# Cached keys of the sample streams: transposed by DMA, not by TensorE and VectorE

**Trace summary.** The page is one execution under the profiler, slowest core; times in us unless marked ns, Lnnn a source line. Parts: engine busy times, 40 slices in busy tenths (PEclk is TensorE's granted clock), DMA queues, the critical chain, the costliest instruction groups (busy, mean ns, idle before and its releaser), DMA issues.

```text
span 2094.1 us, 45630 instructions; the slowest of 8 cores (2086.3 to 2094.1 us)
## 1 busy us (share of the span) xinstructions
PE 2005.8 (96%) x16910; PEld 1109.8 (53%) x16910; DVE 1011.0 (48%) x1889; ACT 1177.4 (56%) x2250; POOL 212.7 (10%) x295
## 2 busy tenths in 40 slices
PE   4999999999999999998898999999999999999998
PEld 2666666665666566665455444444444444444444
DVE  3666666665556646666454533333332423332322
ACT  3677777668888898887788432323232323232322
POOL 3232222321011101100000000000000000000000
PEclk9999999999999999999999999999999999999999
DMA  9633333325355555631449724040504050313111
GB/s 290 178 108 109 102 102 102 110 89 122 72 102 102 114 102 114 108 73 62 118 112 185 149 74 102 16 126 16 126 2 119 21 118 24 87 55 86 51 39 46
DMA packets 138740, 200.70 MB, mean 96 GB/s; under 512 B 76896, under 2 KB 97696, under 8 KB 137632
## 3 DMA queue, kind: packets, MB, share of 16 engines
q1 hardware_dynamic: 97680, 162.13, 25.7%
q0 software_dynamic: 40848, 35.66, 12.4%
HBM read 164.39 MB, written 60.49 MB: 107 GB/s over the span
## 4 chain that ended last, share of the span: by engine, by line
PE 88%; DVE 4%; ACT 3%; issue 2%; DMA 2%; SPq 1%; DVEq 0%; ACTq 0%
PE ps L989 22%; PE ps L976 21%; PE ps L963 12%; PE ps L785 10%; PE ps L1007 7%; PE ps L776 5%; PE ps L878 5%; DMA s_S32s<-sg 2%; ACT s_PT L1036 2%; PE ps L1012 1%; PE ps L912 1%; DVE s_accS L1494 1%; PE ps L757 1%; PE ps L889 1%; PE ps L868 0%
## 5 line engine op out<-in xcount | busy, mean ns | idle before, releaser
L1036 ACT ACTIVATE s_PT<-ps,s_k_btab 128x1024 bf16<-128x1024 f32 (+1 forms) x544 | 568.3, 1085 | 97.1 <-PE ps L1007 77.4
L976 PE MATMUL ps<-s_fT,s_Wup 128*128 128x512 bf16 (+1 forms) x2304 | 455.2, 359 | 2.6 <-ACT s_rst L1191 1.3
L989 PE MATMUL ps<-s_Wdn,s_upT 128*128 128x512 bf16 (+1 forms) x2112 | 457.3, 379 | 0.1
L963 PE MATMUL ps<-s_KV,s_PT 128*128 128x130 bf16 x4224 | 340.1, 224 | 21.3 <-DVE s_accS L1494 20.1
L976 PEld LDWEIGHTS ps<-s_fT,s_Wup 128*128 128x128 bf16 x2304 | 209.2, 98 | 245.9 <-issue 5.5
L989 PEld LDWEIGHTS ps<-s_Wdn,s_upT 128*128 128x128 bf16 (+1 forms) x2112 | 207.4, 98 | 248.3
L1191 ACT ACTIVATE s_rst<-ps 128x512 f32<-128x512 f32 (+1 forms) x288 | 158.5, 555 | 283.8 <-PE ps L976 277.3
L963 PEld LDWEIGHTS ps<-s_KV,s_PT 128*128 128x128 bf16 x4224 | 250.8, 99 | 125.7 <-issue 120.1
L1554 DVE TENSOR_TENSOR s_upT<-s_rst 128x512 bf16<-128x512 f32 (+1 forms) x288 | 182.6, 639 | 246.7 <-ACT s_rst L1191 245.8
L785 PE MATMUL ps<-s_Win,s_hT 128*128 128x512 bf16 (+1 forms) x1056 | 245.8, 381 | 5.6 <-POOL s_Win L1611 4.8
L1205 ACT ACTIVATE s_rst<-ps 128x512 f32<-128x512 f32 (+1 forms) x66 | 39.4, 597 | 329.5 <-PE ps L989 329.5
(11 more groups left out here) (168 smaller groups left out, 1791.6 us busy)
## 6 DMA issues: line engine op xcount, KB each, us to landing
s_xin<-xp SPq DMA_DIRECT2D x32, 512.0 KB, 4.0
s_x1r<-x1s SPq DMA_DIRECT2D x32, 512.0 KB, 5.3
s_xres<-x1s SPq DMA_DIRECT2D x32, 512.0 KB, 5.2
yp<-s_yf SPq DMA_DIRECT2D x32, 512.0 KB, 2.9
s_wst<-win SPq DMA_DIRECT2D x5, 2048.0 KB, 27.7
s_xre<-xp SPq DMA_DIRECT2D x19, 512.0 KB, 4.1
x1s<-s_xre SPq DMA_DIRECT2D x19, 512.0 KB, 3.3
kp<-s_kf SPq DMA_DIRECT2D x32, 256.0 KB, 3.7
```

Source lines behind the costliest of these rows:

```text
L963: ins = pe.matmul(bank[6 + qt][:, s * VW:(s + 1) * VW], lhsT=pt[:, s, q0:q0 + 128], rhs=Vat(h, 2 * m + t), start=m == 0 and t == 0 and s == 0,
L976: ins = pe.matmul(bank[b][:, 0:ntk], lhsT=Wup[:, kc, c_ * 128:(c_ + 1) * 128], rhs=fT[gp % 2][:, kc, 0:ntk], start=kc == 0, stop=kc == 7, ...
L989: ins = pe.matmul(bank[b][0:nt, :], lhsT=upT[:, c_, kk * 128:kk * 128 + nt], rhs=Wdn[c_ // 8][:, c_ % 8, n * 512:(n + 1) * 512], start=c_ ...
L1036: act.activation(out=PT[n % NPT][:, :, 0:w], in_=ps[:, 2 + 2 * sl:4 + 2 * sl, 0:w], func=AF.Exp, bias=C["btab"][:, bi:bi + 1])._wait_ge(S[ ...
```

**Timings so far.**

- median of 3 runs: 2101.76 us (2097.62 to 2103.6)
- profiled execution: 2095.65 us
- its span, slowest core: 2094.1 us
- PE busy: 2005.8 us (96%)
- ACT busy: 1177.4 us (56%)
- DVE busy: 1011.0 us (48%)
- sample pieces, first to last transpose start: 507.4 to 928.5 us
- chain that ended last: PE 88%, DVE 4%, ACT 3%

**Computes.**

```python
D_MODEL = 1024; BATCH = 8; SEQ = 4096; DEC_BATCH = 32; DEC_SEQ = 16; PAST_LEN = 2048
DIFF_HEADS = 4; DIFF_DH = 64; DIFF_DV = 128; D_FF = 4096

def diff_attend(q, k, v, q_pos, k_pos, lam, slopes):
    scale = DIFF_DH ** -0.5
    s1 = jnp.einsum('bqhd,bkhd->bhqk', q[..., :DIFF_DH], k[..., :DIFF_DH]) * scale
    s2 = jnp.einsum('bqhd,bkhd->bhqk', q[..., DIFF_DH:], k[..., DIFF_DH:]) * scale
    ...
    p = jax.nn.softmax(s1 + bias, axis=-1) - lam * jax.nn.softmax(s2 + bias, axis=-1)
    return jnp.einsum('bhqk,bkhv->bqhv', p, v.astype(jnp.float32))

def layer_forward(x, S0, past_k, past_v, start, ...):
    h = rms(x, g_pre_mix); z = h @ w_in
    ...                                  # gated linear attention group (o_g)
    if past_k is None:                   # prompt: 4096 x 4096, block-causal
        ...
    else:                                # sample: 2048 cached keys + 16 new ones
        keys = jnp.concatenate([past_k.astype(kd.dtype), kd], axis=1)
        vals = jnp.concatenate([past_v.astype(vd.dtype), vd], axis=1)
        o_d = diff_attend(qd, keys, vals, q_pos, k_pos, lam, slopes)
    o_d = rms(o_d, g_subln) * (1.0 - lam_init)
    o = jnp.concatenate([o_g, o_d], axis=-1)
    x = x + rms(o @ w_out, g_post_mix)
    f = rms(x, g_pre_ffn)
    f = jnp.square(jax.nn.relu(f @ w_ff_up)) @ w_ff_down
    return x + rms(f, g_post_ffn), kd, vd, S_new
```

**Change tried.** SK1 and SK2 are gone. In their place an event SKD of SyncE transposes a whole piece from `ksb` to `kTs` with one DMA. SKD of piece m + 1 stands right behind SS and SX of piece m and waits for that SS; SKD of piece 0 stands at attention step 24. SS waits for the DMA's semaphore in place of the two copies.

```diff
-COST = {..., "SK1": 0.45, "SK2": 0.45, ...}
+COST = {...}
...
     for m in range(16):
-        ev = [("SK1", m), ("SK2", m)]
-        if m > 0:
-            ev.append(("SP", m - 1))
-        jobs.append(ev + [("SS", m), ("SX", m)])
+        ev = [("SP", m - 1)] if m > 0 else []
+        ev += [("SS", m), ("SX", m)]
+        if m < 15:
+            ev.append(("SKD", m + 1))
+        jobs.append(ev)
...
+    at_step(24, ("SKD", 0))
...
-            elif kind in ("SK1", "SK2"):          # TensorE
-                m = o
-                if kind == "SK1":
-                    pe.wait_ge(S["ks%d" % (m % 2)], 16 * (m // 2 + 1))
-                k0 = 0 if kind == "SK1" else 2
-                for kk in range(2):
-                    for h in range(4):
-                        ins = pe.transpose(bkb[b][:, kk * 4 + h, :], ksb[m % 2][:, k0 + kk, h * 128:(h + 1) * 128], ident[:, :])
-                full(ins, b)
             elif kind == "SS":
                 m = o
-                freed(pe, ("SK1", m))
-                freed(pe, ("SK2", m))
+                pe.wait_ge(S["skt"], 16 * (m + 1))
...
-            elif kind in ("SK1", "SK2"):          # VectorE
-                m = o
-                k0 = 0 if kind == "SK1" else 2
-                if m >= 1 and kind == "SK1":
-                    done(dve, ("SS", m - 1))
-                dve.tensor_copy(kTs[:, k0:k0 + 2, :, :].rearrange("p a h n -> p (a h) n"),
-                                bkb[b][:, :, :])._wait_ge(gfull[b], c + 1).then_inc(gfree[b], 1)
...
+            elif kind == "SKD":                   # SyncE
+                m = o
+                sp.wait_ge(S["ks%d" % (m % 2)], 16 * (m // 2 + 1))
+                if m >= 1:
+                    done(sp, ("SS", m - 1))
+                sp.dma_start_transpose(out=kTs[:, :, :, :].rearrange("p a h n -> p (a h) n"),
+                                       in_=ksb[m % 2][:, :, :].rearrange("p a n -> p (a n)")).then_inc(S["skt"], 16)
```

More of the change, by code:

```diff
@@ L124 @@
 SUBS = {"W1": 4, "W2": 4, "SP": 2}
-COST = {"KV": 0.45, "U": 0.45, "F": 0.25, "O": 0.7, "W0": 0.5, "W1": 0.435, "W2": 0.435, "SK1": 0.45, "SK2": 0.45,
-        "SS": 0.5, "SP": 0.45, "SSN": 0.5, "SPN": 0.45, "UP": 1.73, "DN": 6.9}
+COST = {"KV": 0.45, "U": 0.45, "F": 0.25, "O": 0.7, "W0": 0.5, "W1": 0.435, "W2": 0.435, "SS": 0.5, "SP": 0.45, "SSN": 0.5, "SPN": 0.45, "UP": 1.73, "DN": 6.9}
 def expand(events):
@@ L413 @@
 BANKED = ("T", "A", "C", "KT", "U", "U2", "F", "KV", "O", "W0", "W1", "W2", "QK", "V", "R", "Q2", "K2", "V2",
-          "SK1", "SK2", "SS", "SP", "SSN", "SPN", "UP", "DN")
+          "SS", "SP", "SSN", "SPN", "UP", "DN")
 def bank_table(tl):
@@ L450 @@
     + ["prep", "aprep", "pprep", "vone"]
-    + ["ks0", "ks1", "vs0", "vs1", "sadd", "sexp", "sacc", "szero", "adone", "se", "scrw", "scrr", "sfs", "gst", "gpst", "qm"]
+    + ["ks0", "ks1", "skt", "vs0", "vs1", "sadd", "sexp", "sacc", "szero", "adone", "se", "scrw", "scrr", "sfs", "gst", "gpst", "qm"]
     + ["x1l", "fss", "fln", "fr", "fxn", "ftd0", "ftd1", "gpo", "gpf", "u", "xl", "dss", "dsum", "dln", "dr", "dy", "yst"]
```

**Forecast.** TensorE was taken to set the pace while the sample pieces are worked on. 2101.8 - 17.3 (transposes) + 5 (bare steps) + 5 (waits for the DMA) = 2094.5 us, range 2084 to 2110 us.

**Outcome.** The edit hardly moved the run time (+0.43%).

The changed kernel took 2108.0 us (median) beside 2098.8 us for the kernel before: a ratio of 1.0043, 95% interval 1.0028 to 1.0057. It is 9 us slower, where 7 us less were forecast. The profiled execution took 2108.0 us, its slowest core spans 2106.4 us.

A forecast was written before the change was run, and what follows sets the result against it.

The forecast's parts named there:

- What the transposes cost: Sample pieces on TensorE: 32 halves of 0.54 us each, 17.3 us in all, leave TensorE's path.
- bare steps would be held by ScalarE: Attention steps left without filling work: ScalarE, already 86 to 89% busy, holds them; 5 us given back.
- the scores would wait 5 us for the DMA: Pieces' scores: most pieces just make it and some wait for the transpose DMA; 5 us for all 16.
- 8 to 10 us: Transpose DMA of a whole piece: estimated time, from half-sized later-stage transposes landing after 6.0 us at the median.
- the work that covers it: TensorE's other work from the previous piece's values to the next scores, 9.8 us, while the DMA runs.
- the rival of 2119.5 us: Piece DMA takes 12 us, every piece holds TensorE 2.2 us, 35 us in all; slower overall had chance 0.21.

**Why the prediction was wrong.**

The main cause of the 9 us lost is the order and the pace of the static event list, which the change moved with the transposes, and not the DMA. With two empty events of the same nominal cost back in the places of the transposes, all else as changed, the kernel took 2090.4 us, a ratio of 0.9954 to the kernel before; without them 1.0043. With 15 of the 16 DMAs left out the changed kernel took 2109.5 us, a ratio of 1.0048: no cost of the DMAs shows within the intervals.

The step of the prediction that failed: it took the transposes' time out of TensorE's path and left what stood around them as it was. It gave 5 us back for steps without filling, on ScalarE's account, and nothing for the new neighbours in the list or for the changes of head. The numbers that follow are means of the 8 cores, from the fifth of the prompt's 544 exponents to the start of the last. TensorE's busy time fell by 7.1 us (655.5 to 648.4), but its idle time grew by 17.4 us (47.0 to 64.4): 10.3 us longer. Waits that are new or longer: 11.2 us of the cached keys' values for their exponent, which now stands next to them in the list; 8.9 us for VectorE's copy of the accumulator at changes of head (20.5 to 29.4), of which more fall into stretches without filling; 7.3 us of the prompt's scores for ScalarE's exponents (5.9 to 13.2). Others became shorter, mainly those of the output projection for VectorE. The clock adds to it: it was at the lower level for 40.1 us instead of 20.5, and the halved clock stretches TensorE's work there, by an estimate at most by half of the 19.6 us, 9.8 us. That can be why so little of the transposes' time shows in the busy time.

Point by point:

- What the transposes cost. The cached keys come in 16 pieces, each transposed in two halves of eight blocks. The forecast took 0.54 us for one half, from the start of its transposes to the next start, 17.3 us in all. In the kernel before, a step with such a half lasts 1.33 us from scores to scores (680.15 to 681.48 us) and one without filling 0.88 us (672.09 to 672.97), so a half costs 0.45 us, 14.4 us in all. The term was a fifth too large. In the kernel with the two empty events TensorE's busy time fell by 11.8 us, while its clock was low for 3.4 us more (by an estimate, up to 1.7 us of work), which fits 14.4 us better than 17.3. The rows of the kernel before:

```profile
672.09 0.39 PE L1007 MATMUL ps<-s_qT,s_KV 64*128 64x256 bf16 x4
...
672.97 0.39 PE L1007 MATMUL ps<-s_qT,s_KV 64*128 64x256 bf16 x4
...
680.15 0.39 PE L1007 MATMUL ps<-s_qT,s_KV 64*128 64x256 bf16 x4
```

- That bare steps would be held by ScalarE, for 5 us. This came, and near its size: the prompt's scores waited 7.3 us more for ScalarE in the changed kernel, and 4.1 us more (5.9 to 10.0) in the one with the two empty events. What was missed beside it is the change of head, where filling used to hide VectorE's copy of the accumulator. Stretches of four and more steps without filling went from two to six, and the head changes in them from three to ten. With the pace of the filling lowered from 0.32 to 0.285 us a step, so that it lasts, they were four, and the waits for the copy fell from 29.4 to 22.0 us.
- That everything else in the list would stay beside what it stood beside. Nothing was said on it. The transposes had kept a piece's exponent 9 to 22 attention steps (each a head and 256 keys of the prompt) ahead of its values, but for the last piece; without them it was 0 to 2 steps for 10 of the 16 pieces, and TensorE waited six times for it, 11.2 us. VectorE, for which the forecast counted nothing as it has spare time, is in this chain: it adds the bias ahead of the exponent, and in four of the six waits it began 1.4 to 2.9 us after the scores had ended, as other work stood ahead in its order. Putting the values three pieces of filling back removed the waits of the values, but brought others of about half the size at the output projection, and the ratio was 1.0032.
- That the scores would wait 5 us for the DMA. They never did, on any core. Two things were off. A piece took 2.3 us to issue and landed after 4.4 us at the median, where 8 to 10 us were estimated from the half-sized transposes of the feed-forward stage with their 6.0 us; those stand behind a load of 512 KB issued 0.4 us earlier. And the work that covers it was taken as 9.8 us, the time from one piece's values to the next piece's scores. But the DMA is issued behind the previous scores (they ended at 578.86, the issue is at 578.94 us), and from there to the scores that need it the slowest core had 19.9 us or more; the slowest landing, 14.7 us, was covered too. So a DMA of 12 us would have been covered as well, and the rival of 2119.5 us, in which every piece waits 2.2 us for one, rested on the same misread overlap. The Trainium skill, page "DMA: Bandwidth & Descriptors", section "Rules for kernel authors", says to issue a DMA early, compute, and wait late, so that its fixed cost overlaps; by that rule, the trace agrees, with no wait for the 4.4 us.
- That the clock would stay. It was not spoken of. In the stretch of 500 to 960 us TensorE had five waits of 1.9 us and more on each core, in place of one before, and for 29 of these 40 (3 of the 8 before) a stretch at half the clock began between 1.3 us before and 1.2 us after the end of the wait. The Trainium skill, page "TensorE: Matmul & The Clock Gate", Part 1, section "What's actually happening", says that a gate puts the clock at half or at full rate by how busy the engine has been of late; the trace agrees, with 1.00 ahead of a wait of 2.36 us and 0.50 behind it.
- The range and the sum. The measured 2108.0 us lies within the forecast range of 2084 to 2110 us, but by luck: its upper part was there for waits for the DMA, and there were none. The kernel with the two empty events took 8.1 us less than the kernel before, near the 7 us that were forecast (busy time 11.8 us less, idle time 3.7 us more). That is luck in part: its transposes were worth less than 17.3 us, and the 5 us for the DMA did not occur, and these two errors partly cancel. The sum was one for a kernel whose other events stay where they are.

What stays open: the slower pace and the later values together came to a ratio of 0.9998, about half of the way to 0.9954. Between that kernel and the one with the two empty events, idle time differs by 3.7 us and low clock by 11.1 us (by the same estimate up to 5.6 us of work); which positions bring these back was not tried. The slower pace alone (1.0028) and the later values alone (1.0032) are not clearly apart from the changed kernel's 1.0043, as their intervals overlap with its own, so what each is worth singly is not shown. Nor were the DMAs left out in the order of the kernel before; that their cost is too small to see was shown in the changed order, and in the other order only that no scores waited for them.

**What to carry to other kernels.**

In a kernel whose engines walk one static list, taking work out of the list also moves everything else: look for pairs that the removed work kept apart (an exponent and its user) and for a pace that was set by the total. An engine that is half idle can still be late, if what is waited for stands behind other work in its order. First test such a change with empty events of the old nominal cost in the places of the removed work, then tune. Price a removed piece by the difference of two periods, with it and without it, and not by the length of its row. Count the time that covers a DMA from what releases it to what needs it.

**What had not been expected of the hardware.**

A DMA transpose of a 128 x 2048 bf16 tile within SBUF landed in 4.4 us at the median, 2.3 us of it SyncE's issue, with a DMA share of 0.57 to 0.74 in the stretches from 560 to 920 us; one of half the size behind a load took 6.0 us. Removing 15 such DMAs changed the attention stretch by 0.2 us (712.8 to 712.6). In 29 of 40 cases a single TensorE wait of 2.0 to 2.8 us went with a stretch of 3.4 or 6.8 us at half the clock; in two of them the same eight matmuls took 1.03 and 1.05 us in place of 0.63.
